# A hybrid decoder layer on eight cores: two more ring slots, a twenty-fourth slot, w_x split in quarters, x_rows by k tiles, and two gate/up chunks in two terms

**Profile.** How to read it: one execution, slowest core, us unless ns; L and a number is a source line. 1 busy time by engine, 2 the same in 40 slices (tenths; PEclk the granted TensorE clock), 3 DMA queues, 4 the chain that set the end, 5 groups by cost and what they waited for, 6 DMA issues and landing times.

```text
span 661.1 us, 6164 instructions; the slowest of 8 cores (656.6 to 661.1 us)
## 1 busy us (share of the span) xinstructions
PE 537.7 (81%) x2636; PEld 265.9 (40%) x2636; DVE 165.7 (25%) x250; ACT 164.8 (25%) x214; POOL 2.6 (0%) x13
## 2 busy tenths in 40 slices
PE   1999999998999999998999976666666666666664
PEld 1786666654776688733333321111111111111111
DVE  3775898536233821002000000000000000000002
ACT  3761889547225733402000000000000000000001
POOL 1000000000000000000000000000000000000000
PEclk9999999999999999997999999999999999899999
DMA  8999855469998999999999999999999999999994
GB/s 250 331 335 344 291 193 187 157 248 318 346 343 283 316 344 343 344 347 315 345 345 345 339 340 334 334 339 348 340 336 341 333 346 346 336 347 328 346 339 156
DMA packets 30331, 208.10 MB, mean 315 GB/s; under 512 B 4560, under 2 KB 4576, under 8 KB 5216
## 3 DMA queue, kind: packets, MB, share of 16 engines
q1 hardware_dynamic: 28976, 207.65, 92.4%
q10 hardware_dynamic: 1328, 0.06, 0.1%
HBM read 207.17 MB, written 0.52 MB: 314 GB/s over the span
## 4 chain that ended last, share of the span: by engine, by line
PE 48%; DMA 43%; ACT 4%; DVE 3%; issue 1%; SPq 0%; DVEq 0%
DMA ring<-w_in_ffn 11%; DMA ring<-w_down 10%; DMA spare<-w_in_ffn 10%; PE z_ps L669 9%; DMA late<-w_down 6%; PE bank L558 5%; PE z_ps L392 5%; PE z_ps L394 5%; PE z_ps L393 5%; DMA late<-w_in_ffn 4%; PE bank L392 3%; PE bank L453 3%; PE bank L394 3%; PE bank L393 3%; PE bank L547 2%; DMA ring<-w_x 2%
## 5 line engine op out<-in xcount | busy, mean ns | idle before, releaser
L669 PE MATMUL z_ps<-ring,own 128*64 128x512 f32 x288 | 69.3, 611 | 26.7 <-DMA ring<-w_in_ffn 26.3
L669 PE MATMUL z_ps<-late,own 128*64 128x512 f32 x264 | 62.4, 601 | 19.6 <-DMA late<-w_in_ffn 19.6
L558 PE MATMUL bank<-ring,h_sb 128*64 128x512 f32 x184 | 43.1, 599 | 15.0 <-DMA ring<-w_down 15.0
L392 PE MATMUL z_ps<-act_hi,wx_hi 128*128 128x512 f32 x96 | 39.9, 416 | 15.1 <-DVE act_lo L953 13.7
L669 PEld LDWEIGHTS z_ps<-ring,own 128*64 128x64 f32 x288 | 18.9, 138 | 72.2 <-DMA ring<-w_in_ffn 39.1
L921 ACT ACTIVATE silu_sb<-z_ps 128x256 f32<-128x256 f32 x6 | 2.3, 383 | 178.6 <-PE z_ps L460 178.6
L669 PEld LDWEIGHTS z_ps<-late,own 128*64 128x64 f32 x264 | 16.9, 136 | 61.2 <-DMA late<-w_in_ffn 35.0
L921 ACT ACTIVATE silu_sb<-bank 128x256 f32<-128x256 f32 x5 | 1.9, 383 | 155.5 <-PE bank L460 155.5
L558 PE MATMUL bank<-late,h_sb 128*64 128x512 f32 x120 | 28.6, 601 | 14.7 <-DMA late<-w_down 13.8
L394 PE MATMUL z_ps<-act_hi,wx_lo 128*128 128x512 f32 x96 | 38.4, 400 | 0.0
L393 PE MATMUL z_ps<-act_lo,wx_hi 128*128 128x512 f32 x96 | 38.3, 399 | 0.0
(11 more groups left out here) (206 smaller groups left out, 750.6 us busy)
## 6 DMA issues: line engine op xcount, KB each, us to landing
ring<-w_in_ffn SPq DMA_DIRECT2D x36, 1024.0 KB, 33.2
late<-w_in_ffn SPq DMA_DIRECT2D x33, 1024.0 KB, 32.7
ring<-w_down SPq DMA_DIRECT2D x23, 1024.0 KB, 33.5
ring<-w_out_rows SPq DMA_DIRECT2D x16, 1024.0 KB, 13.6
late<-w_down SPq DMA_DIRECT2D x15, 1024.0 KB, 33.5
spare<-w_in_ffn SPq DMA_DIRECT2D x12, 1024.0 KB, 32.3
ring<-w_x SPq DMA_DIRECT2D x8, 1024.0 KB, 16.1
ring<-w_q SPq DMA_DIRECT2D x8, 1024.0 KB, 17.1
```

The source lines that it names most:

```text
L392: pe.matmul(ps, lh, rh, start=start, stop=False, skip_group_check=shared)
L558: mm = pe.matmul(banks[c // 2][hp * OWN:(hp + 1) * OWN, :], lhs, chunk(kind, n)[:, c * NC:(c + 1) * NC], start=first, stop=last)
L669: mm = pe.matmul(ps[hp * OWN:(hp + 1) * OWN, :], own[:, kt, :], chunk("gu", 8 * i + n)[:, at:at + NC], start=kt == 0, stop=kt == KT - 1)
```

**Timings so far.**

- time, median of 3 runs: 663.57 us (663.11 to 664.03)
- profiled execution, its own time: 662.78 us
- its span, slowest core (core 4): 661.1 us
- spans of the eight cores: 656.6 to 661.1 us
- mean granted TensorE clock, dies 0 and 1: 0.987 and 0.986
- TensorE matmul busy: 537.7 us (81%)
- VectorE, ScalarE busy: 165.7 us, 164.8 us
- DMA: 208.10 MB, mean 315 GB/s
- chain that ended last: PE 48%, DMA 43%, ACT 4%, DVE 3%

**Reference program.**

```python
def hybrid_mixer(hn, ...):
    proj = hn @ w_in
    q, k, v, x_lru, g_lru = jnp.split(proj, ...)
    y_attn = stick_breaking_attention(heads(q), heads(k), heads(v))
    xc = causal_depthwise_conv(x_lru, conv_w, conv_b)
    h = rg_lru(xc, w_rgate, b_rgate, w_igate, b_igate, lru_lambda)
    y_lru = h * jax.nn.gelu(g_lru)
    y = jnp.concatenate([rmsnorm(y_attn, attn_out_norm), rmsnorm(y_lru, lru_out_norm)], axis=-1)
    return y @ w_out

def reference(x, ...):
    hn = rmsnorm(x, pre_mix_norm)
    m = hybrid_mixer(hn, ...)
    x = x + rmsnorm(m, post_mix_norm)
    hn = rmsnorm(x, pre_ffn_norm)
    f = swiglu_ffn(hn, w_gate, w_up, w_down)
    return x + rmsnorm(f, post_ffn_norm)
```

**Patch.**

- `ring` has 13 slots from the start, `spare` is gone; `wx_hi` and `wx_lo` shrink from two whole chunks to four quarters, and w_x is split and released by quarters (a quarter is used for four k tiles).
- `xn_hi` and `xn_lo` move to the last four tiles of `act_hi` and `act_lo`; x_rows is split one k tile at a time, in four buffers. Of the eight `late` slots, the third and the seventh now wait for `z_step` and no more for `u_made`.
- A twenty-fourth slot lies over the scores and soft weights and is free when the last weights are split (`weight_split`). What lay there moves: `uT` goes over `own` and `q_sb`, `scratch` over `yT`, `pairs` over `masked`.
- The loads of `x_own` and `row_gains` are issued behind gate/up chunk 12 and wait for the last weighted sum.
- Gate/up chunks 0 and 1 are multiplied by x (with the gains) and by the mixer's output (with the gains) apart, into two banks, ahead of the norm's scale; VectorE puts the two together with that scale.
- Estimated times in the plan are changed, which changes the slots that chunks take; the order of the chunks stays.

```diff
-RING = 11
+RING = 13
...
-            wx_hi = sb("wx_hi", [P, 2, CHUNK], F32R, mix)
-            wx_lo = sb("wx_lo", [P, 2, CHUNK], F32R, mix)
+            wx_hi = sb("wx_hi", [P, 4, CHUNK // 4], F32R, mix)
+            wx_lo = sb("wx_lo", [P, 4, CHUNK // 4], F32R, mix)
...
-        spare = sb("spare", [P, 2, CHUNK])
...
-        xn_hi, xn_lo = (t[:, 8:16, :].rearrange("p (u b) n -> p u b n", u=2) for t in (act_hi, act_lo))
+        xn_buffers = [t[:, 12:16, :].rearrange("p (u h) (b n) -> p u h b n", h=2, b=TB)[:, u, :, :, :]
+                      for t in (act_hi, act_lo) for u in range(2)]
...
         for n in range(8):
             u = n % 4
-            first_free[RING + n] = (z_step if u < 2 else u_made, 4 * (u + 1))
-            free_at.append(Z_START + 14 + 13 * u if u < 2 else U_START + 42 + 12 * (u - 2))
-        for n in range(2):
-            first_free[RING + 8 + n] = (x_done, HEADS)
-            free_at.append(132)
-        for n in range(2):
-            first_free[RING + 10 + n] = (wide_turned, 4 * (n + 3))
-            free_at.append(Z_START + 32 + 11 * n)
+            first_free[RING + n] = (z_step, 4 * (u + 1)) if u < 3 else (u_made, 14 if n == 3 else 16)
+            free_at.append(Z_START + (12.5, 26, 35)[u] if u < 3 else U_START + (43 if n == 3 else 49.5))
+        for n in range(2):
+            first_free[RING + 8 + n] = (wide_turned, 4 * (n + 3))
+            free_at.append(Z_START + 31 + 9.5 * n)
+        first_free[len(slots) - 1] = (weight_split, TB)
+        free_at.append(U_START)
...
-                if key == ("out", 5):
-
-                    sp.wait_ge(weight_split, TB)
+                if key == ("gu", 12):
+
+                    sp.wait_ge(u_made, KT)
                     sp.dma_start(resid[:, :], x_own).then_inc(tail_loaded, 16)
-                    sp.wait_ge(pairs_ready, 1)
+                    sp.wait_ge(lru_done, HEADS)
                     sp.dma_start(gain_rows[:, :], row_gains).then_inc(tail_loaded, 16)
...
                 for kt in kts:
                     if n < 2:
                         pe.wait_ge(xT_split, kt + 1)
-                    cols = slice(kt * P, (kt + 1) * P)
-                    mm = products(bank[n % 4], (wx_hi[:, n % 2, cols], wx_lo[:, n % 2, cols]),
+                    h, cols = 4 * n + kt // 4, slice(kt % 4 * P, (kt % 4 + 1) * P)
+                    if kt % 4 == 0:
+                        pe.wait_ge(wx_split, SPLIT_ORDER.index(h) + 1)
+                    mm = products(bank[n % 4], (wx_hi[:, wx_place[h], cols], wx_lo[:, wx_place[h], cols]),
                                   (act_hi[:, kt, :], act_lo[:, kt, :]), kt == 0, kt == KT - 1)
-                if kts[-1] == KT - 1:
-                    mm.then_inc(x_done, 1)
+                    if kt % 4 == 3:
+                        mm.then_inc(x_quarter, 1)
...
-            def wx_part(n):
-                await_chunk(act, "wx", n)
-                if n >= 2:
-                    act.wait_ge(x_done, n - 1)
-                copy_high(wx_hi[:, n % 2, :], chunk("wx", n), wx_high)
+            def wx_part(h):
+
+                await_chunk(act, "wx", h // 4)
+                m = SPLIT_ORDER.index(h)
+                if m >= 4:
+                    act.wait_ge(x_quarter, m - 3)
+                copy_high(wx_hi[:, wx_place[h], :], wx_quarter(h), wx_high)
...
+            def xn_part(kt):
+                if kt % 4 == 0:
+                    await_chunk(act, "xn", kt // 4)
+                if kt >= 4:
+
+                    act.wait_ge(u_made, kt - 3)
+                copy_high(xn_hi[kt % 4], xn_chunk(kt), xn_high)
...
+            pe.wait_ge(raw_out, 1)
+            into_ffn(0, [0], bank[2], x_turned, True, False, used=False)
+            pe.wait_ge(mix_ready, 1)
+            turn_raw(bank[1], mixed)
+            into_ffn(0, [1], bank[2], x_turned, False, False, used=False)
+            pair_sum(3, 2)
+            pe.wait_ge(raw_out, 2)
+            into_ffn(0, [0], bank[3], mixed_turned, True, False)
+            for b in range(2):
+                pe.wait_ge(resid_ready, b + 1)
+                turn(bank[7 * b], resid[:, b * NC:(b + 1) * NC], 4, normed_turned)
+            into_ffn(0, [1], bank[3], mixed_turned, False, True)
...
+                    step(nc.vector.tensor_scalar(gu_sb[:, :], bank[3], rstd_mix, None, ALU.mult))
+                    step(nc.vector.tensor_tensor(gu_sb[:, :], gu_sb[:, :], bank[2], ALU.add))
+                    nc.vector.tensor_scalar(gu_sb[:, :], gu_sb[:, :], rstd_ffn, None, ALU.mult).then_inc(gu_out, 1)
```

More of the change, by code:

```diff
@@ L82, in decoder_layer @@
     use("q", [0, 1], 50, 1.8)
-    use("gates", [0], 138, 1)
+    use("gates", [0], 143.5, 1)
     use("wx", [4], 62, 1)
@@ L93, in decoder_layer @@
     use("g", range(6, 8), 145, 1.8)
-    use("k", range(4), 150, 2)
+    use("k", range(4), 148, 1.8)
     Z_START, U_START = 160, 223
-    use("k", range(4, 6), Z_START + 9, 2)
-    use("k", range(6, 8), Z_START + 22, 2)
+    use("k", range(4, 6), Z_START + 5.5, 2)
+    use("k", range(6, 8), Z_START + 19, 2)
     use("out", range(8, 14), Z_START + 45.5, 1.75)
     use("out", range(14, 16), Z_START + 58, 1.75)
-    use("xn", [0], U_START, 1)
-    use("xn", [1], U_START + 3, 1)
+    use("xn", [0], U_START + 2, 1)
+    use("xn", [1], U_START + 12, 1)
     for n in range(8):
-        use("v", [n], U_START + 5 + 6.3 * n, 6.3)
+        use("v", [n], U_START + 1 + 6.35 * n, 6.3)
         if n in (1, 3):
-            use("xn", [2 + n // 2], U_START + 12 + 6.3 * n, 1)
-    use("out", range(8), U_START + 55, 1.75)
+            use("xn", [2 + n // 2], U_START + 17.5 + 6.4 * n, 1)
+    use("out", range(8), U_START + 52, 1.75)
     FFN_START = U_START + 79
@@ L130, in decoder_layer @@
         ident = sb("ident", [P, P])
-        gains = sb("gains", [P, 3 * KT])
+        gains = sb("gains", [P, 3 * KT + 4])
         in_gain, y_gain, ffn_gain = (gains[:, n * KT:(n + 1) * KT] for n in range(3))
+        both_gain = gains[:, 3 * KT:3 * KT + 4]
         valid_sb = sb("valid_sb", [P, CORES])
-        prm = sb("prm", [P, HEADS, PARAMS + 3])
+        prm = sb("prm", [P, HEADS, PARAMS])
+        coef = sb("coef", [P, HEADS, 3])
         stat = sb("stat", [P, 32])
@@ L155, in decoder_layer @@
         masked = sb("masked", [P, 2 * P])
+        tok_sq = masked[:, 0:2 * OWN].rearrange("p (a n) -> p a n", a=2)
+        pairs = masked[:, P:2 * P]
+        own_flat = own[:, :, :].rearrange("p k n -> p (k n)")
+        uT = [own_flat[:, 0:NC], own_flat[:, NC:2 * NC], q_sb[:, :]]
         ring = sb("ring", [P, RING, CHUNK])
@@ L161, in decoder_layer @@
             act_lo = sb("act_lo", [P, KT, SEQ], F32R, mix)
-            wx_hi = sb("wx_hi", [P, 2, CHUNK], F32R, mix)
-            wx_lo = sb("wx_lo", [P, 2, CHUNK], F32R, mix)
+            wx_hi = sb("wx_hi", [P, 4, CHUNK // 4], F32R, mix)
+            wx_lo = sb("wx_lo", [P, 4, CHUNK // 4], F32R, mix)
         late = sb("late", [P, 8, CHUNK])
-        spare = sb("spare", [P, 2, CHUNK])
         wide = sb("wide", [P, 2, HH, NC])
-        xn_hi, xn_lo = (t[:, 8:16, :].rearrange("p (u b) n -> p u b n", u=2) for t in (act_hi, act_lo))
+        xn_buffers = [t[:, 12:16, :].rearrange("p (u h) (b n) -> p u h b n", h=2, b=TB)[:, u, :, :, :]
+                      for t in (act_hi, act_lo) for u in range(2)]
+        xn_hi, xn_lo = ([t[:, part, :, :] for t in xn_buffers] for part in range(2))
         with ExitStack() as first:
@@ L188, in decoder_layer @@
         with ExitStack() as tail:
[L190 to L204, removed]
+            with ExitStack() as over_weights:
+                weights_slot = sb("weights_slot", [P, CHUNK], stack=over_weights)
+                h_sb = sb("h_sb", [P, 2, 4, OWN], stack=over_weights)
+                silu_sb = sb("silu_sb", [P, 4, OWN], stack=over_weights)
+                resid = sb("resid", [P, 2 * NC], stack=over_weights)
+                mixed = sb("mixed", [P, 2 * NC], stack=over_weights)
+                gained = sb("gained", [P, 2 * NC], stack=over_weights)
+                gain_rows = sb("gain_rows", [16, 2 * P], stack=over_weights)
+        scratch = yT[:, :, :].rearrange("p k n -> p (k n)")
         end_row = gained
@@ L208, in decoder_layer @@
         gu_sb = q_sb
+        x_turned, mixed_turned = (row_scale[:, n * 4 * OWN:(n + 1) * 4 * OWN].rearrange("p (k n) -> p k n", k=4)
+                                  for n in range(2))
         consts_ready = sem("consts_ready")
@@ L282, in decoder_layer @@
         mix_ready = sem("mix_ready")
+        both_gain_ready = sem("both_gain_ready")
+        raw_turned = sem("raw_turned")
+        raw_out = sem("raw_out")
         resid_ready = sem("resid_ready")
@@ L301, in decoder_layer @@
         slots = [ring[:, n, :] for n in range(RING)] + [late[:, n, :] for n in range(8)]
-        slots += [spare[:, n, :] for n in range(2)]
         slots += [wide[:, n, :, :].rearrange("p h n -> p (h n)") for n in range(2)]
+        slots.append(weights_slot[:, :])
```

(221 more changed lines are left out.)

34 lines of the change are left out of this document (13 added, 21 removed).

**Forecast.** TensorE sets the pace up to the feed-forward, loads behind it; only less DMA idling before the loads' last pause counts. 6.2 us for two chunks plus 1.4 for the w_x wait make 7.6: 656.0 us, range 650.5 to 660.5.

**Effect.** New time over old: 0.9929, so faster.

The changed kernel takes 0.9929 of the time of the kernel before (95% interval 0.9906 to 0.9953), 659.0 us against 663.7: 4.7 us faster.

The account below looks back on a forecast made before the run.

Parts of the forecast that it names:

- What bounds the end: Behind the feed-forward's start loads are the limit; the end moves only by less DMA idling before their final stop.
- Which pause is the last: Loads at 205 to 215 us, 277 and 198 GB/s, about 3 us unused; a w_v chunk's issue waited until 209.97.
- Where the two chunks come from: Two more ring slots from the start move two w_v-side chunks of 1.05 MB, 3.1 us each, into the early load gap.
- the first pause: Loads in slices 4 to 8, at 157 to 291 GB/s where 344 is possible: about 31 us unused.
- The second pause: Loads at 205 to 215 us, 277 and 198 GB/s: about 3 us unused, the final stop of the loads.
- the term of 6.2 us: Two chunks loaded early, kept ahead by two activation slots freed after the twelfth score step: 2 x 3.1 us.
- The first wait of TensorE: At the second w_x split, PE waited 1.4 us; quarters remove this and bring every later release forward: 1.4 us.
- The twenty-fourth slot: Free after 220 us, when the queue is full; little gain was counted.
- The two terms for the first two gate/up chunks: They fill the gap after w_out, but loads run at full rate there: nothing gained.
- The way to the other side: Finer splits and the residual load's wait pause loads around 265 to 275 us, 2 us more waits: 665.5 us; slower 0.05.

Follow-up runs that it names:

- The control on that chip: The changed kernel itself, run again on the third chip with no further edit; median span 654.6 us, against 659.7 for the kernel before.

**Why the prediction was right on the gain, and where its sum was off.**

The main cause is two slots. With the third and the seventh slot over the activations given back to the loads after the twelfth score step, instead of in the value stage, the pause of the loads at 200 to 225 us is gone. With these two alone held back, the median core took 660.0 us, against 654.6 for the changed kernel and 659.7 for the kernel before on the same chip. That is 5.4 us, all of the gain. It was forecast that the time falls to 656.0 us (650.5 to 660.5), and 659.0 us came.

**What bounds the end.** The prediction said that behind the last pause of the loads only their lead counts, in MB divided by 340 GB/s. This held in the profiles to within 1 us. A lead of 1.7 MB at 640 us is 5.0 us, and 4.7 us were measured; with the two slots held back the lead was -0.1 MB, and there was no gain. The control on that chip is the least good fit: the lead of its profile was 1.0 MB, or 3.0 us, and the four cores it is taken from had a median span of 655.4 us, 3.8 less than the 659.2 of the kernel before. From 374 us on the windows show a DMA share of 1.00 and 339 to 341 GB/s, before and after. The Trainium skill, "HBM Reference", section "Specifications (TRN2)", gives about 358 GB/s for each core when both cores of a pair load. The 340 measured here lie 5% under that, so by this figure, as an estimate, the long rest of the kernel has no more than that to give.

**Which pause is the last, and the slots that end it.** Right: 205 to 215 us. The prediction took the two slots over the activations as what keeps two chunks of lead, 2.1 MB or 6.2 us. The lead at 225 us was 2.3 MB in the profile, 6.8 us, and holding the two slots back took 1.9 MB of it away.

**Where the two chunks come from: wrong.** The prediction let two more ring slots carry them into the first pause, from 66 to 140 us, and called the slots over the activations only what keeps them ahead. With the two ring slots held back to the end of the x products, the lead at 140 us fell from 1.7 to 0.4 MB, yet at 225 us it was 1.8 MB against 2.0, and the time 655.0 us against 654.6. The ring slots are needed for something else: up to 120 us the changed kernel had no lead (0.0 MB), and without them it was 2.1 MB behind the kernel before. They make good what the halved w_x buffers take, as SyncE waited 84.3 us in all for splits of w_x, against 38.5 before; that these buffers are the whole of it was not tried. The second pause had bytes of its own to give: its five windows of 5 us, from 200 to 225 us, ran at 335, 241, 312, 282 and 313 GB/s before, which at 344 leaves 1.2 MB unused. The prediction had counted 3 us of this, but had not used it in its sum. The rest of the lead is there at 160 us without the ring slots too (0.5 MB). What was won ahead of this point, where all slots are full, was lost there when the slots came late: the kernel with the two slots over the activations held back came to 200 us with 0.9 MB of lead and left 225 us with 0.1. So it is in part luck that the term of 6.2 us came out at 6.8.

**The first wait of TensorE, 1.4 us: nothing.** The wait for the second w_x split is gone, and that was to bring all releases forward. It was 1.4 us on the core shown, but 0.3 to 1.1 on four others and none on three. Counted from the first product, the issue of the last w_v chunk came after 195.1 us before (median of the cores), and after 194.4 with everything changed but the two slots over the activations. So the releases came 0.7 us earlier, and the kernel still took 660.0 us, 0.3 more than the kernel before. One core's row was taken for the kernel's, and the time did not follow even the part that was real.

**The twenty-fourth slot "counts little": wrong, though it adds nothing to the sum.** Once the loads are 2 MB ahead they run out of slots in the value stage. Without the slot the DMA share was 0.81 and the rate 267 GB/s in 260 to 280 us (median of the cores), against 332 and 312 GB/s in two kernels that have it, and the kernel took 1.2 to 2.3 us more than these two, on a chip with a lower clock and with intervals that overlap. The slot does not make lead, it keeps it.

**The two terms for the first two gate/up chunks: right, nothing to measure.** With one term the ratio to the kernel before was 0.9943, on a chip where the kernel with two ring slots held back had 0.9941. The profiles did show a dip behind w_out that the prediction denied (310 GB/s in 300 to 312 us before, 346 after, 0.4 MB). The kernel with one term had 342 there and 346 in the 18 us behind it, which speaks against the two terms as what ended it.

**The way to the other side.** The prediction feared a new pause around 265 to 275 us from finer splits and the wait ahead of the residual's load. SyncE did wait 6.0 us there (core 5), but the loads did not pause: the DMA share was 1.00 and the rate 332 GB/s in 260 to 280 us.

**What was lost behind the last pause.** The prediction kept the lead constant from 225 us on. It fell from 2.3 to 1.5 MB by 300 us, as the rate was 332 to 334 GB/s where the kernel before had 336 to 344, and stood at 1.7 MB at 640 us. This closes the sum. Of the 7.6 us forecast, 1.4 are the term of TensorE, which gave nothing; the lead at 225 us was 0.6 us more than two chunks; and 0.7 MB, 2.0 us, were lost from it by 640 us. That leaves 4.8 us, and 4.7 were measured. A window of the changed kernel's core 5:

```profile
240.00:260.00 20.00, 20.00 (x186) 17.23 (x185) 4.15 (x6) 7.95 (x14) 0.00 (x0) 1.00 1.00 320
```

The engines count as busy all the time (1.00) at 320 GB/s, so it is no pause. The kernel with the two slots over the activations held back had 340 there (median of its cores at the full clock). Whether the loads ahead of schedule, with all slots taken and single chunks in the queue, are themselves the reason was not tried; it stays open.

**What to carry to other kernels.**

When slots limit the loads of a kernel that ends bound by its loads, find the last place where the loads pause, and the buffer whose release ends that pause: in this kernel slots given earlier than that were worth only what that place let through. Here two buffers of 1 MB released some 60 us earlier (at 197 instead of about 257 us) were worth all of 5 us, and two that were free from the start instead of after the last x product were worth 0.4, less than the cores of one execution differ by. Look also at what the room for a new slot was taken from: two buffers that shrink can hold other slots longer and use the new ones up. Compare cumulated MB by time between two kernels, over all cores, rather than one core's gaps; it tells at which time a gain is made, and at which it is given back.

**What was not expected.**

- A DMA share of 1.00 did not mean the full rate: on one core it stood at 1.00 with 320 GB/s (240 to 260 us, changed kernel), and on another, in the same stretch before the change, at 0.99 with 348. For the progress of loads the GB/s column is the one to read.
- Cores of one execution differ in the start of the first product by about 2 us (12.5 to 14.4 us before the change, 12.3 to 14.4 after), and, before the change, in the wait behind it from nothing to 1.4 us.
